# Compressed branch of the prompt group: both key heads in one product, and the waits, masks, gates and exponentials around it reordered

## The chip, the core and the metric

The kernel runs on one core of one Trainium2 chip. The metric is device time in microseconds (us) of one execution; the figure of a kernel is the median of its runs. The engines are named as the profile names them: PE (TensorE, matrix products, with PEld for its weight loads), DVE (VectorE), ACT (ScalarE), POOL (GpSimd) and SP (the queue that issues most transfers). PE writes only into PSUM, eight banks of 512 numbers on each of 128 partitions; DVE and ACT read it from there.

## The reference, cut to what matters

One inference step of a two-layer decoder for a prompt group (512 tokens) and a sample group (8 sequences of 4 tokens). The part in question lies in layer 0, in the sparse attention of the prompt: the compressed branch. Keys and values are averaged over 31 overlapping blocks of 32 tokens and go through a small linear map per key head; the queries attend to these 31 blocks, and a sigmoid gate scales the result.

```python
kcmp, vcmp = compress_kv(kc, vc, w_ck, w_cv)          # 31 compressed blocks, 2 key heads of 64
cmp_end = jnp.arange(kcmp.shape[1]) * 16 + 31
o_cmp, p_cmp = gqa_attend(q, kcmp, vcmp, cmp_end[None, :] <= qpos[:, None])
...
o_nsa = gate[..., 0:1] * o_cmp + gate[..., 1:2] * o_slc + gate[..., 2:3] * o_win
```

`gqa_attend` masks the scores, takes the softmax over the blocks, sets masked entries to 0 and multiplies by the values. There are 8 query heads, 4 on each of 2 key heads; a query row is 64 wide.

## The kernel before, in words

Every engine has its own program, written out by hand in the order in which it runs; the engines are held together by semaphores only. There is no planner: an instruction that waits holds everything behind it on its engine.

The stretch around the change is the end of the first stage. The list `FIRST` gives the order of that stage's accumulators for PE and for ACT alike: 15 blocks of the input projection ("in"), with the compressed caches of the 8 samples ("mean" and "cmp") threaded between them, and at its end "cmp 6", "mean 7", "pool 0" to "pool 3", "cmp 7". Four accumulators of two PSUM banks each take turns: "mean 7" has banks 4 and 5, "pool 0" banks 6 and 7, "pool 1" banks 0 and 1.

Right after "cmp 6" PE runs `prompt_inputs` (its products go through the helper at L1694, its transposes stand at L1855 to L1860): the compressed keys into bank 0, the compressed values into bank 5, transposes of values and gates into banks 1 to 4, then the scores of all queries against the compressed keys into banks 6 and 7, and at last the gates of the sample group (bank 0). Each key head is 64 rows of `kcp`, so a score product has 64 contraction rows and 32 columns: 4 query chunks x 2 key heads x 4 query tiles make 32 products. The semaphore `prep_pe` counts these steps: 6 is the scores, 7 the gates. PE then waits for `pc_dve` 1 before "mean 7".

DVE follows: for both halves it masks and sums the sample group's gates (L1314, L1315), adds the block mask to the scores while it takes them out of PSUM into `pcm` (L1319), raises `pc_dve` to 1, takes the row minimum and subtracts it (L1329, L1330; `pc_dve` 2), waits for the exponential, sums it, inverts the sum, multiplies by the gates in 8 operations (L1339), by `anyblock` (L1341; zero for the first 31 queries), and scales `pcm` (L1342; `pc_dve` 3).

ACT empties "mean 7" (L804), "pool 0" (L854), takes the exponential of `pcm` (L860), and empties the rest (L854, L848, L849). Behind that it copies the turned probabilities (L865) and takes a small exponential of 8 columns for the second layer (L892), ahead of the prompt's attention.

PE, behind "cmp 7", waits until the last four accumulators of `FIRST` are empty, computes the first two score tiles of the prompt's attention, and turns `pcm` (`pc_turn`, L1917). With that the loop over 32 units of the prompt's attention begins (scores L1694, exponential L875, transposes L1942), and the sample group's attention and the dense layers come behind it.

Of the kernel before, what the change touches and what calls it, by code (L numbers as in the profile page):

```python
# [30 lines left out]
ALU = mybir.AluOpType  # L31
# [3 lines left out]
P = 128  # L35
# [244 lines left out]
def decoder_step(nc, a, w, o):  # L280

    with ExitStack() as ctx:
# [13 lines left out]
        def S(name):  # L296

            if name not in sems:
                sems[name] = ctx.enter_context(nc.semaphore(name))
            return sems[name]  # L300
# [28 lines left out]
        def C(name):  # L329
            at, n = CONST[name]  # L330
            return cst[:, at:at + n]
# [45 lines left out]
        convp = small[:, 192:216].rearrange("p (c t) -> p c t", c=8)  # L377
        kcp = small[:, 256:288]
        gpr = small[:, 288:384].rearrange("p (q n) -> p q n", q=4)
# [294 lines left out]
        def _(act):  # L674
# [140 lines left out]
            def prompt_inputs():  # L815
                act.wait_ge(S("prep_dve"), 1)
                act.wait_ge(S("prep_pe"), 1)
                act.activation(kcp, ps[:, 0, 0:32], ACT.Copy).then_inc(S("prep_ready"), 1)
                act.wait_ge(S("prep_pe"), 2)
# [11 lines left out]
            for kind, k in FIRST:  # L831
# [24 lines left out]
                if (kind, k) == ("cmp", 6):  # L856
                    prompt_inputs()
                elif (kind, k) == ("pool", 0):
                    act.wait_ge(S("pc_dve"), 2)
                    act.activation(pcm, pcm, ACT.Exp, scale=-1.0).then_inc(S("pc_exp"), 1)  # L860
# [29 lines left out]

            act.wait_ge(S("sp_abs"), 1)
            act.activation(spb[:, 16:24], spb[:, 24:32], ACT.Exp, scale=-1.0).then_inc(S("sp_exp"), 1)  # L892
            for u in range(34):
# [241 lines left out]
        def _(dve):  # L1135
# [117 lines left out]
            def small_inputs():  # L1253
                acc_emptied(dve, ACC["in", VCM])
                dve.wait_ge(S("pool_set"), 3)
                for g in range(2):
                    rows = slice(64 * g, 64 * g + 64)
                    for c in range(4):
                        dve.tensor_scalar(qbd[rows, :].rearrange("p (b g c t) -> p b g c t", g=2, c=4, t=4)[:, :, g, c, :],
                                          sample(big[rows, Q + c, TP:T]), -1.0 / SC, None, ALU.mult)  # L1260
                dve.memset(mv4, 0.0)
                dve.memset(vnew, 0.0)
                dve.memset(mp, 0.0)
# [46 lines left out]


            for hb in range(2):
                dve.wait_ge(S("prep_pe"), 7)
                link(dve.tensor_tensor(grw, ps[:, 0, 64 + 32 * hb:88 + 32 * hb], C("headmask"), ALU.mult))  # L1314
                link(dve.tensor_reduce(grow[:, hb, :], grw.rearrange("p (h r) -> p r h", r=3), AXX, ALU.add))  # L1315

            dve.wait_ge(S("prep_pe"), 6)
            for k in range(2):
                last = dve.tensor_tensor(pcm[:, 512 * k:512 * k + 512].rearrange("p (h n) -> p h n", h=4),  # L1319
                                         ps[:, 6 + k, :].rearrange("p (h n) -> p h n", h=4),  # L1320
                                         C("cmpbias").unsqueeze(1).to_broadcast([P, 4, P]), ALU.add)
            link(last)
            dve.sem_inc(S("pc_dve"), 1)
# [5 lines left out]
            link(dve.tensor_reduce(pcs[:, 0, :], pc3, AXX, ALU.min))  # L1329
            dve.tensor_tensor(pc3, pc3, over(pcs[:, 0, :]), ALU.subtract).then_inc(S("pc_dve"), 1)  # L1330
            dve.wait_ge(S("pc_exp"), 1)
            link(dve.tensor_reduce(pcs[:, 1, :], pc3, AXX, ALU.add))
            link(dve.reciprocal(pcs[:, 2, :], pcs[:, 1, :]))
            dve.wait_ge(S("gates_ready"), 2)
            r4 = pcs[:, 2, :].rearrange("p (h q) -> p h q", q=4)
            gv = gpr.rearrange("p q (g c r) -> p g c r q", g=2, c=4)
            for c in range(4):
                for g in range(2):
                    last = dve.tensor_tensor(r4[:, 4 * g + c, :], r4[:, 4 * g + c, :], gv[:, g, c, 0, :], ALU.mult)  # L1339
            link(last)  # L1340
            link(dve.tensor_scalar(r4[:, :, 0], r4[:, :, 0], C("anyblock"), None, ALU.mult))  # L1341
            dve.tensor_tensor(pc3, pc3, over(pcs[:, 2, :]), ALU.mult).then_inc(S("pc_dve"), 1)  # L1342
# [347 lines left out]
        def _(pe):  # L1690
# [154 lines left out]
            def prompt_inputs():  # L1845
# [16 lines left out]
                pe.wait_ge(S("prep_ready"), 1)  # L1862
                for u in range(32):
                    c, g, qt = u // 8, u // 4 % 2, u % 4
                    rows = slice(64 * g, 64 * g + 64)

                    at = (4 * c + qt) * 32
                    last = mm(ps[:, 6 + g, at:at + 32], big[rows, Q + c, qt * P:qt * P + P],
                              kcp[rows, :], True, True)
                last.then_inc(S("prep_pe"), 1)  # L1870
# [6 lines left out]
                pe.wait_ge(S("gates_ready"), 2)  # L1877
                pe.wait_ge(S("pc_dve"), 1)

            for kind, k in FIRST:  # L1880
                g = ACC[kind, k]
                pa, pb = 2 * (g % 4), 2 * (g % 4) + 1
                acc_free(pe, g)
                if kind == "in":
                    last = plain(g, WSEG["w_in"][0] + k, h, 8, 0, KC, None if k else "h_ready")
# [28 lines left out]
            def pc_turn():  # L1914
                pe.wait_ge(S("pc_dve"), 3)
                for hd in range(8):
                    last = pe.transpose(ps[:, 4 + hd // 4, (hd % 4) * P:(hd % 4) * P + P], pcm[:, hd * P:hd * P + P], ident)  # L1917
                    if hd % 4 == 3:
                        last.then_inc(S("prep_pe"), 1)
# [464 lines left out]
```

## Time and profile before

| | us |
|---|---|
| median of 3 runs | 1878.0 (1877.51 to 1881.91) |
| the profiled execution's own time | 1877.96 |
| its span, first to last instruction | 1876.0 |
| PE busy | 1778.1 (95%) |
| DVE busy | 928.8 (50%) |
| ACT busy | 689.2 (37%) |
| mean granted clock of TensorE | 0.982 |

The busy shares are means over the span. Which engine ends last in a stretch is read from the chain of waits, which is followed back from the last instruction. "Issue" in it is time in which an engine waited for nothing that the profile shows. The granted clock is a share of TensorE's full speed: 1.00 is 2.4 GHz and 0.50 is 1.2 GHz. The records of PE are modelled at their ends, and one fp32 product is two records.

### The profile page before, as it was taken

What the parts mean: (1) busy time and instruction counts of PE and PEld (TensorE: products, weight loads), DVE (VectorE), ACT (ScalarE), POOL (GpSimd) and SP (SyncE); (2) the same over time, 40 slices, a digit from 0 to 9 for tenths busy, and PEclk for the clock granted to TensorE, in tenths of its full rate; (3) what the DMA queues carried; (4) which work ended last, traced back from release to release, by engine and by line L of the source; (5) the groups of instructions that cost most, each with busy time, mean ns of one, the idle gap of its engine ahead of it and who ended that gap; (6) DMA issues with size and microseconds to landing.
All of it is one profiled execution on the core that took longest, in us unless ns stands there. A gap on an engine that the chain in (4) does not pass through costs nothing.

```text
span 1876.0 us, 32164 instructions
## 1 busy us (share of the span) xinstructions
PE 1778.1 (95%) x13639; PEld 1628.3 (87%) x13639; DVE 928.8 (50%) x1360; ACT 689.2 (37%) x1158; POOL 207.4 (11%) x195
## 2 busy tenths in 40 slices
PE   5998988889999999999999998999999999999996
PEld 4786655688968999999999988898869999999996
DVE  5895865438342644444212857646333644444213
ACT  2113754556244522222222437545244422222221
POOL 2441013122011000000000010213001000000000
PEclk9998999999999999999999999899999999999998
DMA  6896228835452122222223222436522222222221
GB/s 252 345 389 244 94 85 344 339 113 185 157 243 65 53 86 89 89 89 83 88 82 96 62 82 91 158 123 225 191 112 80 68 90 84 84 89 87 85 90 67
DMA packets 61736, 256.98 MB, mean 137 GB/s; under 512 B 11280, under 2 KB 11680, under 8 KB 47984
## 3 DMA queue, kind: packets, MB, share of 16 engines
q1 hardware_dynamic: 42528, 141.96, 23.1%
q0 software_dynamic: 14528, 105.18, 13.9%
q10 hardware_dynamic: 4576, 8.34, 1.3%
q8 instruction: 79, 1.29, 0.3%
q14 instruction: 25, 0.20, 0.0%
HBM read 247.12 MB, written 12.68 MB: 138 GB/s over the span
## 4 chain that ended last, share of the span: by engine, by line
PE 85%; DVE 6%; ACT 3%; DMA 3%; issue 1%; POOL 1%; SPq 0%; DVEq 0%; ACTq 0%; POOLq 0%
PE ps L1694 82%; PE ps L2029 2%; PE ps L1942 1%; DVE wring_r L1226 1%; DMA work<-in_memv 1%; ACT whi_r L732 1%; DMA mc<-in_cmpv,idx 1%; DVE work L1179 1%; ACT work L932 1%; DMA big<-in_mem 1%; DVE x L1184 1%; DMA cst<-in_const 1%; DVE mc L1655 1%; DMA mc<-in_slck,idx 0%; DVE rinv L1163 0%
## 5 line engine op out<-in xcount | busy, mean ns | idle before, releaser
L1694 PE MATMUL ps<-work_r,whi_r 128*128 128x272 f32 x4352 | 755.4, 290 | 15.9 <-DVE wring_r L1226 7.9
L1694 PEld LDWEIGHTS ps<-work_r,whi_r 128*128 128x128 f32 x4352 | 628.1, 189 | 27.5 <-issue 11.8
L732 ACT ACTIVATE whi_r<-wring 128x1024 fp32r<-128x1024 f32 (+1 forms) x232 | 242.4, 1045 | 781.3 <-PE ps L1694 780.1
L1694 PE MATMUL ps<-work_r,wring_r 128*128 128x272 f32 x2432 | 508.5, 290 | 0.0
L1226 DVE TENSOR_TENSOR wring_r<-wring,whi_r 128x1024 fp32r<-128x1024 f32 (+1 forms) x232 | 281.2, 1212 | 419.3 <-ACT whi_r L732 419.2
L1694 PEld LDWEIGHTS ps<-work_r,wring_r 128*128 128x128 f32 x2432 | 383.6, 190 | 0.0
L1694 PE MATMUL ps<-mc_r,whi_r 128*128 128x272 f32 x1216 | 246.7, 288 | 0.0
L610 POOL TENSOR_TENSOR sums<-sums 128x544 f32<-128x544 f32 (+1 forms) x60 | 83.5, 1392 | 1089.1 <-ACT sums L686 1087.6
L1694 PE MATMUL ps<-big_r,whi_r 128*128 128x272 f32 (+1 forms) x960 | 193.9, 287 | 0.0
L1694 PEld LDWEIGHTS ps<-mc_r,whi_r 128*128 128x128 f32 x1216 | 189.3, 188 | 0.2
L1694 PEld LDWEIGHTS ps<-big_r,whi_r 128*128 128x128 f32 x960 | 151.4, 189 | 0.6 <-DVE wring_r L1226 0.4
L1694 PE MATMUL ps<-mc_r,wring_r 128*128 128x272 f32 x704 | 147.7, 288 | 0.0
L1694 PE MATMUL ps<-work,wring 128*128 128x272 f32 x480 | 115.7, 401 | 6.7 <-DVE work L1174 6.7
L1694 PEld LDWEIGHTS ps<-work,wring 128*128 128x128 f32 x480 | 92.3, 195 | 26.1 <-issue 7.3
L1694 PEld LDWEIGHTS ps<-mc_r,wring_r 128*128 128x128 f32 x704 | 110.6, 189 | 0.0
L1573 DVE TENSOR_TENSOR kstore<-ps,rinv 128x544 f32<-128x544 f32 x44 | 31.9, 724 | 153.8 <-PE ps L1694 153.8
L1568 DVE TENSOR_TENSOR big<-ps,rinv 128x544 f32 (+1 forms) x44 | 31.9, 724 | 112.1 <-PE ps L1694 112.1
L1694 PE MATMUL ps<-sums,cst 128*128 128x272 f32 (+1 forms) x176 | 49.9, 414 | 22.4 <-DMA cst<-in_const 14.2
L1694 PE MATMUL ps<-work,big 128*64 128x128 f32 (+3 forms) x552 | 56.2, 330 | 4.0 <-ACT work L885 3.7
L804 ACT ACTIVATE big<-ps 128x544 f32<-128x544 f32 (+1 forms) x23 | 14.2, 616 | 123.3 <-PE ps L1694 123.3
L1694 PEld LDWEIGHTS ps<-sums,cst 128*128 128x128 f32 x176 | 32.3, 199 | 28.9 <-DMA cst<-in_const 14.2
L1694 PEld LDWEIGHTS ps<-work,big 128*64 128x64 f32 (+2 forms) x552 | 33.3, 135 | 23.5 <-ACT work L885 17.8
(319 smaller groups left out, 1963.2 us busy)
## 6 DMA issues: line engine op xcount, KB each, us to landing
wring<-w_ffn SPq DMA_DIRECT2D x88, 512.0 KB, 3.6
wring<-w_down SPq DMA_DIRECT2D x32, 512.0 KB, 3.6
mc<-in_memk POOLq DMA_DIRECT2D x12, 1024.0 KB, 9.1
wring<-w_w_out SPq DMA_DIRECT2D x16, 512.0 KB, 4.1
wring<-w_mk SPq DMA_DIRECT2D x16, 512.0 KB, 3.6
wring<-w_mv SPq DMA_DIRECT2D x16, 512.0 KB, 3.7
wring<-w_xq SPq DMA_DIRECT2D x16, 512.0 KB, 3.7
wring<-w_xo SPq DMA_DIRECT2D x16, 512.0 KB, 3.6
```

The lines of the kernel that those rows point to most:

```text
L610: pool.tensor_tensor(ssum[:, 0:wd], sq[:, 0, 0:wd] if c == 1 else ssum[:, 0:wd], sq[:, c % 2, 0:wd], ALU.add).then_inc(S("sq_summed"), 1)
L732: act.activation(dst, src, ACT.Copy).then_inc(S("w_hi"), 1)
L932: act.activation(piece, piece, ACT.Exp, bias=sst[:, 3 * hb + 2, 1:2], scale=SC, accum_out=sxs[:, k:k + 1]).then_inc(S("sx_exp"), 1)
L1179: dve.tensor_tensor(y[:, c, :], y[:, c, :], rinv[:, :], ALU.mult).then_inc(S("y_scaled"), 1)
L1184: dve.tensor_tensor(x[:, c, :], x[:, c, :], y[:, c, :], ALU.add).then_inc(S("x_ready"), 1)
L1226: dve.tensor_tensor(lo, src, F(hi), ALU.subtract).then_inc(S("w_lo"), 1)
L1568: dve.tensor_tensor(halves(hid[j]), accp[g % 4], halves(rinv[:, :]), ALU.mult).then_inc(drained[g % 4], 1)
L1573: dve.tensor_tensor(halves(uprow[:, j, :]), accp[g % 4], halves(rinv[:, :]), ALU.mult).then_inc(drained[g % 4], 1)
L1655: link(dve.tensor_tensor_scan(mix[:, m, 0:TP], big[:, m, 0:TP], big[:, 8 + m, 0:TP], 0.0, ALU.mult, ALU.add))
L1694: return pe.matmul(out, lhsT, rhs, start=start, stop=stop, **kw)
L1942: last = pe.transpose(ps[:, 4 + g, k * P:k * P + P], pp[:, u % 2, g, k * P:k * P + P], ident)
L2029: last = pe.transpose(ps[:, j, r * P:r * P + P], kt_[:, at:at + P], ident)
```

## The change

The compressed keys are laid out block by block: head 0 in rows 0 to 63 and columns 0 to 31, head 1 in rows 64 to 127 and columns 32 to 63, zeros elsewhere (DVE clears the tile first, ACT fills it with two copies instead of one). One product with 128 contraction rows and 64 columns then gives both heads; its output goes to two runs of 32 columns in one bank. 16 products take the place of 32, and the scores lie in PSUM by (chunk, head) in another order, which the mask addition undoes. PE's wait for `pc_dve` 1 moves from before "mean 7" to before "pool 0", and "pool 1" waits for `pc_dve` 2; DVE adds the block masks first and handles the sample gates behind them, so that `pc_dve` counts one step more. The `anyblock` factor goes onto the gates, ahead of DVE's wait for the exponential, and one multiplication takes the place of the 8. ACT takes the small exponential (L892 before) between emptying "mean 7" and "pool 0".

```diff
-        kcp = small[:, 256:288]
+        kcp = small[:, 512:576]
...
-                act.activation(kcp, ps[:, 0, 0:32], ACT.Copy).then_inc(S("prep_ready"), 1)
+                act.activation(kcp[0:64, 0:32], ps[0:64, 0, 0:32], ACT.Copy)
+                act.activation(kcp[64:P, 32:64], ps[64:P, 0, 0:32], ACT.Copy).then_inc(S("prep_ready"), 1)
...
+                elif (kind, k) == ("mean", 7):
+                    act.wait_ge(S("sp_abs"), 1)
+                    act.activation(spb[:, 16:24], spb[:, 24:32], ACT.Exp, scale=-1.0).then_inc(S("sp_exp"), 1)
                 elif (kind, k) == ("pool", 0):
-                    act.wait_ge(S("pc_dve"), 2)
+                    act.wait_ge(S("pc_dve"), 3)
                     act.activation(pcm, pcm, ACT.Exp, scale=-1.0).then_inc(S("pc_exp"), 1)
...
-            act.wait_ge(S("sp_abs"), 1)
-            act.activation(spb[:, 16:24], spb[:, 24:32], ACT.Exp, scale=-1.0).then_inc(S("sp_exp"), 1)
...
                 dve.memset(mv4, 0.0)
+                dve.memset(kcp, 0.0)
...
+            dve.wait_ge(S("prep_pe"), 6)
+            pc4 = pcm.rearrange("p (g k c n) -> p k g c n", g=2, k=2, c=2)
+            for k in range(2):
+                last = dve.tensor_tensor(pc4[:, k], ps[:, 6 + k, :].rearrange("p (g c n) -> p g c n", g=2, c=2),
+                                         C("cmpbias").unsqueeze(1).unsqueeze(1).to_broadcast([P, 2, 2, P]), ALU.add)
+            link(last)
+            dve.sem_inc(S("pc_dve"), 1)
             for hb in range(2):
                 dve.wait_ge(S("prep_pe"), 7)
                 link(dve.tensor_tensor(grw, ps[:, 0, 64 + 32 * hb:88 + 32 * hb], C("headmask"), ALU.mult))
                 link(dve.tensor_reduce(grow[:, hb, :], grw.rearrange("p (h r) -> p r h", r=3), AXX, ALU.add))
-
-            dve.wait_ge(S("prep_pe"), 6)
-            for k in range(2):
-                last = dve.tensor_tensor(pcm[:, 512 * k:512 * k + 512].rearrange("p (h n) -> p h n", h=4),
-                                         ps[:, 6 + k, :].rearrange("p (h n) -> p h n", h=4),
-                                         C("cmpbias").unsqueeze(1).to_broadcast([P, 4, P]), ALU.add)
-            link(last)
             dve.sem_inc(S("pc_dve"), 1)
...
             dve.tensor_tensor(pc3, pc3, over(pcs[:, 0, :]), ALU.subtract).then_inc(S("pc_dve"), 1)
+            dve.wait_ge(S("gates_ready"), 2)
+            gcmp = gpr.rearrange("p q (h r) -> p h q r", r=3)[:, :, :, 0]
+            link(dve.tensor_scalar(gcmp[:, :, 0], gcmp[:, :, 0], C("anyblock"), None, ALU.mult))
             dve.wait_ge(S("pc_exp"), 1)
             link(dve.tensor_reduce(pcs[:, 1, :], pc3, AXX, ALU.add))
             link(dve.reciprocal(pcs[:, 2, :], pcs[:, 1, :]))
-            dve.wait_ge(S("gates_ready"), 2)
             r4 = pcs[:, 2, :].rearrange("p (h q) -> p h q", q=4)
-            gv = gpr.rearrange("p q (g c r) -> p g c r q", g=2, c=4)
-            for c in range(4):
-                for g in range(2):
-                    last = dve.tensor_tensor(r4[:, 4 * g + c, :], r4[:, 4 * g + c, :], gv[:, g, c, 0, :], ALU.mult)
-            link(last)
-            link(dve.tensor_scalar(r4[:, :, 0], r4[:, :, 0], C("anyblock"), None, ALU.mult))
+            link(dve.tensor_tensor(r4, r4, gcmp, ALU.mult))
...
-                for u in range(32):
-                    c, g, qt = u // 8, u // 4 % 2, u % 4
-                    rows = slice(64 * g, 64 * g + 64)
-
-                    at = (4 * c + qt) * 32
-                    last = mm(ps[:, 6 + g, at:at + 32], big[rows, Q + c, qt * P:qt * P + P],
-                              kcp[rows, :], True, True)
+                for u in range(16):
+                    c, qt = u // 4, u % 4
+                    at = (4 * (c % 2) + qt) * 32
+                    last = mm(ps[:, 6 + c // 2, :].rearrange("p (g n) -> p g n", g=2)[:, :, at:at + 32],
+                              big[:, Q + c, qt * P:qt * P + P], kcp.rearrange("p (g n) -> p g n", g=2), True, True)
...
                 pe.wait_ge(S("prep_ready"), 5)
                 pe.wait_ge(S("gates_ready"), 2)
-                pe.wait_ge(S("pc_dve"), 1)
...
                 acc_free(pe, g)
+                if kind == "pool" and k < 2:
+                    pe.wait_ge(S("pc_dve"), k + 1)
...
             def pc_turn():
-                pe.wait_ge(S("pc_dve"), 3)
+                pe.wait_ge(S("pc_dve"), 4)
```

## Rows read from the trace of the kernel before

**Rows 1.** The page: its head, and the chain's share of the span by engine.
```profile
span 1876.0 us, 32164 instructions
PE 85%; DVE 6%; ACT 3%; DMA 3%; issue 1%; POOL 1%; SPq 0%; DVEq 0%; ACTq 0%; POOLq 0%
```

**Rows 2.** Chain of waits in order of time: start, duration (us), what.
```profile
164.55 2.54 issue
...
171.73 1.28 ACT L860
...
173.03 1.07 ACT work L860
...
175.76 0.70 DVE rinv L1339 x8
...
178.03 1.87 PE ps L1917 x8
...
180.52 0.10 ACT spb L892
...
311.35 7.89 DMA mc<-in_slck,idx
```

**Rows 3.** Timeline of PE: start, duration (us), line, operation, tiles, stationary and moving shapes.
```profile
156.37 1.04 PE L1855 MATMUL ps<-cst,big 128*128 128x128 f32 x8
...
158.10 5.48 PE L1694 MATMUL ps<-small,big 64*128 64x32 f32 x64
163.51 1.04 PE L1694 MATMUL ps<-small,cst 32*128 32x24 f32 x4
167.09 2.06 PE L1694 MATMUL ps<-cst,big 128*128 128x128 f32 x8 [2.54 <-issue]
168.94 5.04 PE L1694 MATMUL ps<-mc,work 128*128 128x272 f32 x16
...
176.59 0.71 PE L1694 MATMUL ps<-big 64*128 64x128 f32 x8 [1.74 <-ACT vstore L849]
```

**Rows 4.** Windows: stretch, length, busy PE, PEld, DVE, ACT, POOL (records), granted clock, DMA.
```profile
155.51:156.53 1.02, 1.02 (x11) 1.02 (x11) 0.00 (x0) 0.20 (x1) 0.86 (x1) 1.00 1.03 434
...
158.17:161.14 2.97, 2.97 (x48) 2.97 (x49) 0.00 (x0) 1.97 (x4) 0.00 (x0) 1.00 1.03 423
161.14:163.55 2.41, 2.41 (x21) 2.35 (x19) 0.00 (x0) 0.00 (x0) 0.00 (x0) 0.50 0.98 415
...
171.00:172.00 1.00, 1.00 (x5) 0.77 (x5) 0.00 (x0) 0.98 (x2) 0.00 (x0) 0.81 0.00 0
...
178.00:179.00 1.00, 0.97 (x5) 0.97 (x6) 0.96 (x3) 0.00 (x0) 0.00 (x0) 0.60 0.00 0
...
185.00:186.00 1.00, 1.00 (x8) 0.52 (x8) 0.96 (x3) 0.41 (x3) 0.00 (x0) 0.99 0.00 0
```

**Rows 5.** Timeline of DVE; in brackets the idle time before and its releaser.
```profile
164.66 0.18 DVE L1314 TENSOR_TENSOR rinv<-ps,cst 128x24 f32<-128x24 f32 x1 [13.29 <-PE ps L1694]
...
165.53 1.29 DVE L1319 TENSOR_TENSOR work<-ps,cst 128x512 f32<-128x512 f32 x2
...
168.21 1.23 DVE L1330 TENSOR_TENSOR work<-work,rinv 128x1024 f32<-128x1024 f32 x1
174.12 1.22 DVE L1332 TENSOR_REDUCE rinv<-work 128x32 f32<-128x1024 f32 x1 [4.68 <-ACT work L860]
...
176.49 0.23 DVE L1341 TENSOR_SCALAR rinv<-rinv,cst 128x8 f32<-128x8 f32 x1
```

**Rows 6.** Timeline of ACT, with the same columns.
```profile
159.98 0.22 ACT L828 ACTIVATE small<-ps 128x96 f32<-128x96 f32 x1
169.19 0.60 ACT L804 ACTIVATE big<-ps 128x512 f32<-128x512 f32 x1 [8.99 <-PE ps L1694]
171.00 0.71 ACT L854 ACTIVATE mc<-ps,par 128x544 f32<-128x544 f32 x1 [1.22 <-PE ps L1694]
...
173.99 1.91 ACT L854 ACTIVATE mc<-ps,par 128x544 f32<-128x544 f32 x3
```

## The prediction

> **What bounds the kernel now.** I read the page first: PE is busy for 95% of the span and 85% of the chain that ended last lies on it [rows 1]. So a gain needs either less work on PE or a stretch in which PE waits. The chain in order of time shows such a stretch: from 164.55 to 178.03 us it leaves PE's short products, goes through DVE, ACT and DVE again, and comes back to PE only with `pc_turn` [rows 2]. The timelines of PE, DVE and ACT [rows 3, 5, 6] give the order inside it:
>
> - PE computes the 32 score products (64 records) from 158.10 to 163.51, then the sample gates, and stops.
> - DVE, idle for 13.29 us until 164.66, masks the sample gates before it adds the block masks at 165.53. Only then may PE go on: "mean 7" at 167.09, after 2.54 us without work.
> - ACT can empty "pool 0" at 171.00 at the earliest, loads a function table at 171.73 and takes the exponential from 173.03 to 174.10. DVE had its subtraction ready at 169.44 (168.21 + 1.23) and idles for 4.68 us.
> - DVE sums, inverts, multiplies and scales from 174.12; PE turns the result from 178.03.
>
> So the late wait is ACT's place in the queue behind "pool 0", which is late because PE stopped before "mean 7". The attention behind 178.03 is a loop over PE, ACT and DVE that starts with this result.
>
> **The change, step by step.** All times are those of the profiled execution (1877.96 us; its span is 1876.0, and the median of the runs is 1878.0, so a shift inside the span is taken off 1878.0 as it stands).
>
> *Products.* At the full clock 48 records took 2.97 us, 0.062 each, with the weight loads busy throughout; at half clock 21 took 2.41 [rows 4]. 32 records with twice the moving columns replace 64. If weights stay the limit, a record keeps 0.062: 2.0 us. The other end is the 128x128 products at 155.51 [rows 4]: 1.02 us for the 8 records of that kind, 0.128 each, or 4.1 us. I take 0.07, near the first, because the weight load has the same 128 columns: 2.2 us, so the scores end at 160.35 in place of 163.51, all of it ahead of the point (161.14) where the clock fell.
>
> *ACT's second copy of the keys and DVE's clearing of the tile.* The copy is one more small operation, at most 0.22 like the other small one at 159.98 [rows 6]. It runs under PE's transposes; its effect is that the gates come about 0.1 later, at 160.3, just before PE asks for them. The clearing is one operation in DVE's queue ahead of a stretch with 13.29 us idle [rows 5]: nothing. Without that cover it would cost about the same 0.2.
>
> *DVE's order.* The masks can be added 0.1 after the products end (as DVE started 0.1 after the gates' end at 164.55): 160.45. The addition takes 1.29, the four gate operations 0.87 (164.66 to 165.53), minimum and subtraction with their gaps 2.62 (166.82 to 169.44) [rows 5]. The other access pattern of the addition could at worst double its 1.29; I take it as equal, as the elements are the same. DVE is ready at 165.3, 4.1 us earlier.
>
> *Waits on PE.* "Mean 7" now follows the sample gates directly, at about 161.0. "Pool 0" waits for the masks (161.75) and "pool 1" for the gates (162.7); PE is still busy with the accumulator before in both cases, so these waits hold nothing. What was queued behind the old wait (five more accumulators) starts 6 us earlier.
>
> *ACT's order.* "Mean 7" took 2.06 at half clock [rows 3], about half of that at full clock. Emptying it takes 0.60, the table load 1.28, the small exponential with its gaps about 0.2, emptying "pool 0" 0.71 [rows 2, 6]. At full clock ACT is through at 164.85 and the exponential waits for DVE (165.3); at half clock "mean 7" ends near 163.2 and ACT is through at 166.05. The exponential takes 1.07 and ends at 166.4 or 167.1, where it ended at 174.10. I take 166.8, a gain of 7.3. The load is not removed: it is moved to where DVE is still at work. "Pool 0" is emptied up to 1.5 us later for it, and nobody waits: the accumulator that needs those banks is "cmp 7", three accumulators on.
>
> The load began 0.02 behind the emptying of "pool 0" and the exponential stands right at its end, so a switch cost 1.28 here [rows 2, 6]. The Trainium skill (ScalarE: Activation LUTs, What ACT_TABLE_LOAD costs) adds a drain of about 1.38 us to each load, which speaks against a load ahead of "pool 0": by that the sum would be about 1.4 smaller, 6.6 instead of 8.0.
>
> *Gates in one operation.* From 174.12 to 178.03 DVE's tail took 3.91. The eight multiplications (0.70) become one and the `anyblock` factor (0.23) moves under the wait for the exponential, which shrinks from 4.68 to about 1.3 but still covers it. One operation of the kind of that factor stays, so 0.7 goes: 3.2, and DVE ends at 170.0. Now ACT and PE are late as well: behind the exponential ACT empties "pool 1" to "pool 3" (1.91 less 0.1 of overlap), 0.69 later PE starts its first two score tiles (175.90 to 176.59), which take 0.71 [rows 3, 6]: 3.2 too. So the turn starts at 170.1 instead of 178.03: 7.9 us.
>
> *The small exponential* leaves the head of the attention: 0.10 [rows 2].
>
> *Clock.* The turn ran at half clock: 1.87 for 8 transposes [rows 2], 1.04 with its pipeline end for 8 at 156.37 [rows 3]. The clock fell there (0.60 at 178.00) after PE had mostly paused since 174.85, and was back by 185.0 (0.99) [rows 4]. A similar pause stays, so I carry this over at 0, with bounds of 1.0 gained (the turn at full clock) and 1.5 lost (a half-clock stretch some 3 us longer on a busy PE).
>
> Sum: 7.9 + 0.1 = 8.0 us, hence **1870.0 us**. Its own range is 1867.5 to 1872.0 (exponential 0.3 earlier or later, clock +1.0 to -1.5, and a little for later clock falls that meet other work).
>
> **Rivals.**
>
> 1. *The products don't get faster.* Their output goes to two separate runs of one bank, and no product of the trace of before does that. If they took as long as before (5.4 us, 3.2 more than I took), all that follows would come 3.2 later: gain 4.8, 1873.2 us. For it: nothing in the rows; against it: only the weights limited the old ones. PSUM — Partial Sum Buffer, Specifications, in the Trainium skill says that any access pattern that isn't contiguous slows matmuls significantly; no run here shows it yet. Chance 0.08.
>
> 2. *PE becomes the bound.* The clock fell at 161.14 with PE at work on small records and came back at 171.2, about 4 us after "mean 7" began [rows 4]. If it stays down until "cmp 7", the 16 pool records take 7.8 us (5.04 measured, of which 2.2 at half clock: 2.8 + 1.1 at full, twice that at half), from 163.0 to 170.8; "cmp 7" twice its 0.87, the copies 0.7, the score tiles 1.4: the turn at 174.7, a gain of 3.3 and 1874.6 us. Against it: the dense products now come without a pause, and such a stretch brought the clock back before. Chance 0.08.
>
> 3. *Slower: half clock through the attention.* The half-clock stretch at its head was 6.8 us. PE is busy there for whole microseconds [rows 4], so each added microsecond at half speed costs about 0.5. From a stretch of 23 us on the 8.0 are eaten; at 30 us it would be 11.6 lost, 1881.6 us. Against it: the same work brought the clock back once. Chance 0.03.
>
> 4. *The time is given back to a transfer.* The chain holds gathers of 7.89 us at 311.35 [rows 2]; if such transfers ran on their own schedule, nothing would be gained: 1878 us. Against it: the places they fill are freed by PE's later work, so their issue moves with it. Chance 0.04.
>
> **How the numbers follow.** The forecast has 0.77. A measurement of this kernel can tell about 0.3%, 5.6 us, from no change; so faster means under 1872.4. Of the forecast's 0.77 some 0.05 lie above that, nearly all of rivals 1, 2 and 4 count as no change: faster 0.74, same 0.23, slower 0.03. The range from 1866.5 to 1873.5 takes in the forecast and the first rival.
>
> **What would show it.** PE's score products: 32 records in about 2.2 us from 158.1, and "mean 7" right behind the gates at about 161 with no pause of 2.54. On DVE the mask addition stands before the gates, and its wait for the exponential is 1 to 2 us. On ACT the table load stands before the emptying of "pool 0", and the exponential of `pcm` ends at 166.4 to 167.1 with no load in front. The turn starts near 170. The attention keeps its length from there, and everything behind it comes 8 us earlier. The forecast is wrong if the products take over 4 us, if PE reaches "cmp 7" after 170, or if the shift at the turn is larger than at the end of the span.

## The result, and the profile after

The changed kernel takes 1874.55 us, the median of 17 runs (1870.2 to 1880.02), beside 1880.07 us for 17 runs of the kernel before on the same chip (1875.81 to 1885.26). The ratio is 0.9978 with a 95% interval of 0.9968 to 0.9988: 4.1 us won (2.3 to 6.0; the two medians alone lie 5.5 apart), half of the 8.0 forecast. The interval leaves out 1, but the gain is below the 5.6 us that the prediction set as its bound for calling a kernel faster. The forecast of 1870.0 and its range of 1866.5 to 1873.5 missed the time.

The profiled execution took 1874.0 us. Its page, head and the chain's shares by engine, beside [rows 1]:

```profile
span 1872.2 us, 32095 instructions
PE 85%; DVE 6%; ACT 3%; DMA 3%; issue 1%; POOL 1%; SPq 0%; DVEq 0%; ACTq 0%; POOLq 0%
```

The chain's shares are the same to a per cent; 3.8 us of span are too little to show there. The chain of waits after, in order of time (start, duration, what), beside [rows 2]:

```profile
154.74 1.35 PE ps L1694 x10
...
157.73 3.53 PE ps L1694 x32
161.31 0.04 issue
161.36 1.30 DVE work L1318 x2
...
165.03 1.23 DVE work L1333
166.29 1.06 ACT work L864
167.45 1.23 DVE rinv L1338
...
170.62 1.75 PE ps L1916 x8
...
187.64 0.49 ACT work L889
...
303.90 8.64 DMA mc<-in_slck,idx
...
312.58 4.53 PE ps L2028 x20
```

The late wait is gone: the chain runs from the score products straight into DVE's mask addition and on to the exponential, and the pause of 2.54 us and the table load have left it. The turn starts at 170.62 in place of 178.03. Three rows of this chain serve as marks in every trace below: the first product of `prompt_inputs` (154.74 here; over all traces it lies between 153.4 and 159.8, kernels with the same work ahead of it included, so distances count from it), the turn, and ACT's first copy of the attention's turned probabilities that lies on the chain (187.64; it is the same copy, the twelfth, in every trace). The same marks in the kernel before, and its 20 transposes behind the second gather:

```profile
155.18 1.35 PE ps L1694 x10
...
195.14 0.49 ACT work L885
...
319.28 2.40 PE ps L2029 x20
```

From the first product to the turn it was 178.03 - 155.18 = 22.85 us and is 15.88: 6.97 won. At the copy it is 39.96 against 32.90: 7.06. But the 20 transposes behind the gather, 2.40 before, take 4.53, and the spans differ by 3.8. So in these two traces the lead is made as designed, nearly at the size forecast, and then in part lost at places far behind the change.

PE's timeline after, beside [rows 3], shows the products and what follows them without a pause:

```profile
157.56 3.68 PE L1694 MATMUL ps<-small,big 128*128 128x64 f32 x32
161.18 0.62 PE L1694 MATMUL ps<-small,cst 32*128 32x24 f32 x4
161.73 1.16 PE L1694 MATMUL ps<-cst,big 128*128 128x128 f32 x8
162.80 3.97 PE L1694 MATMUL ps<-mc,work 128*128 128x272 f32 x16
...
169.85 0.72 PE L1694 MATMUL ps<-big 64*128 64x128 f32 x8 [2.20 <-ACT vstore L850]
```

DVE and ACT after, beside [rows 5] and [rows 6]; in brackets the idle time before and its releaser:

```profile
161.36 1.29 DVE L1318 TENSOR_TENSOR work<-ps,cst 128x512 f32<-128x512 f32 x2 [11.05 <-PE ps L1694]
...
167.45 1.22 DVE L1338 TENSOR_REDUCE rinv<-work 128x32 f32<-128x1024 f32 x1 [1.05 <-ACT work L864]
...
169.09 0.21 DVE L1341 TENSOR_TENSOR rinv<-rinv,small 128x32 f32<-128x32 f32 x1
```

```profile
163.54 1.28 ACT L861 ACT_TABLE_LOAD   x1
164.83 0.21 ACT L861 ACTIVATE spb<-spb 128x8 f32<-128x8 f32 x1
164.95 0.70 ACT L855 ACTIVATE mc<-ps,par 128x544 f32<-128x544 f32 x1
166.29 1.06 ACT L864 ACTIVATE work<-work 128x1024 f32<-128x1024 f32 x1 [0.64 <-DVE work L1333]
```

DVE's wait for the exponential shrank from 4.68 to 1.05. ACT is through at 165.65 and waits 0.64 for DVE: DVE's path decides, as forecast at full clock. The windows after (length, busy PE, PEld, DVE, ACT, POOL, granted clock, DMA), beside [rows 4]:

```profile
159.00:161.00 2.00, 2.00 (x21) 2.00 (x19) 0.00 (x0) 0.75 (x3) 0.00 (x0) 1.00 1.01 418
...
168.00:170.00 2.00, 0.15 (x2) 0.18 (x4) 1.90 (x4) 1.70 (x4) 0.00 (x0) 1.00 0.06 25
170.00:172.00 2.00, 1.95 (x16) 1.71 (x16) 1.93 (x5) 0.46 (x1) 0.00 (x0) 0.73 0.00 0
172.00:174.00 2.00, 0.62 (x4) 0.26 (x4) 0.40 (x3) 1.74 (x9) 0.00 (x0) 0.50 0.00 0
174.00:176.00 2.00, 2.00 (x8) 1.02 (x10) 1.48 (x4) 0.88 (x5) 0.00 (x0) 0.50 0.00 0
```

The clock holds through the products, where it had fallen before at 161.14, and falls at the turn, behind two microseconds in which PE worked for 0.15.

### The profile page after: what moved, and what is told of

Its sections match the earlier page's. It is cut to its first block, busy times and chain, and to the rows that moved or that the text cites. A ratio compares the mean times of both kernels' runs of the same rounds, so it can differ in the third digit from the quotient of the medians.

```text
span 1872.2 us, 32095 instructions
## 1 busy us (share of the span) xinstructions
PE 1776.2 (95%) x13607; PEld 1627.4 (87%) x13607; DVE 927.1 (50%) x1354; ACT 689.5 (37%) x1159; POOL 206.3 (11%) x195
## 4 chain that ended last, share of the span: by engine, by line
PE 85%; DVE 6%; ACT 3%; DMA 3%; issue 1%; POOL 1%; SPq 0%; DVEq 0%; ACTq 0%; POOLq 0%
PE ps L1694 82%; PE ps L2028 2%; PE ps L1941 1%; DVE wring_r L1228 1%; DMA work<-in_memv 1%; ACT whi_r L732 1%; DVE work L1181 1%; DMA mc<-in_cmpv,idx 1%; ACT work L934 1%; DVE x L1186 1%; DMA big<-in_mem 1%; DMA cst<-in_const 1%; DVE mc L1655 1%; DMA mc<-in_slck,idx 0%; DVE rinv L1165 0%
```

## The experiments

The theory from these two traces: the turn is earlier as built, and the rest is lost where PE waits and the clock falls behind the wait. The rivals: one part of the change gives less than thought, or the profiled execution of before flattered it.

**Each half, the change again, and warm products at the gather.** The first is the kernel before with only the products merged, the second the changed kernel with the old products:

```
 products_only:      before + kcp in two blocks + 16 products with 64 columns
 all_but_products:   after, kcp and the 32 products as before
 warm_gather:  after, + if hb and not k:          # ahead of k_turn(1, 0)
               +     for _ in range(12): mm(ps[:, 0, 0:P], C("ones"), C("ones"), True, True)
```

> The kernel before with the merged products alone (and the mask addition that undoes their order); waits, DVE's order, gates and the small exponential as before. Theory C (clock): merging saves hardly any work. In the changed kernel a record of the merged product took 0.111 us, 32 of them 3.55; in the kernel before the records of the two key heads ran in pairs, 8 in 0.473 us, so 64 would take 3.8 at full clock. What the merge gives is that the clock stays at 1.00 past 161 us; so the scores end about 1.9 us earlier, the sample gates take 0.6 instead of 1.05, the turn of the probabilities comes 2 to 5 us earlier counted from the first product of this part (22.85 before), and the whole is 0.5 to 4 us faster. Theory W (work): half the products, so the scores take about 3.5 whatever the clock is; then the clock falls near 161 as before, and the turn comes 1.9 us earlier at most.

> The changed kernel with the 32 products of the kernel before and their layout; waits, order of DVE, gates and small exponential as changed. Theory C: the clock falls in the score products again (5.4 us for 64 records), mean 7 follows at half clock, and the turn comes about 4 us earlier than in the kernel before (22.85 us after the first product of this part) instead of 7.0; the whole is 2 to 3 us slower than the changed kernel. Rival: the order alone gives all of the gain, the turn comes 7 us earlier and the whole equals the changed kernel within 1 us.

> The changed kernel once more, for a second trace beside its first. Theory G (chance at the gather): the 3 to 4 us that the first trace loses between 311 and 323 us, where PE waits for the gathered keys of the second half of the sample group and the clock falls to 0.50 behind it, come from where the clock happens to fall; in a second trace the fall may be missing, and then the lead of 7 to 8 us from the turn lasts to the end. Theory S (system): the earlier start puts the gather into a busier queue or always lets the clock fall there; then the second trace shows the fall at the same wait and the lead behind it is 4 to 5 us again. Time by both: 4 to 6 us below the kernel before.

> The changed kernel with 12 products more (ones by ones into a bank that is free) on PE just before it waits for the gathered keys of the second half of the sample group: 24 records of about 0.11 us, 2.6 us of a wait of 3 to 4.6 us. If the fall of the clock behind that wait costs the 2.4 us that the first trace of the changed kernel shows (20 transposes in 4.53 instead of 2.40), the clock stays at 1.00 there and the time is 1 to 3 us below the changed kernel. If the gather alone sets the end, or the fall is rare, the time is the same within 1 us.

Ratios to the kernel before, run beside them: products_only 0.9999 (0.9985 to 1.0014), all_but_products 0.9961 (0.9946 to 0.9976), the change again 0.9970 (0.9958 to 0.9982), warm_gather 0.9960 (0.9945 to 0.9976). The merged products, alone, bring nothing that can be measured (the interval leaves 2.8 us either way), against the 0.5 to 4 us expected by theory C. The other edits without them bring no less than the whole, as the rival had it. The second trace of the change shows the fall of the clock behind the gather again, which is theory S. The 12 products of ones kept the clock up there (2.40 for the transposes), but their gain over the change alone is within the intervals. Chain of products_only, then of all_but_products:

```profile
157.70 1.35 PE ps L1696 x10
...
178.25 0.67 PE ps L1917 x4
...
193.57 0.49 ACT work L886
```

```profile
155.64 1.35 PE ps L1692 x10
...
172.53 0.60 PE ps L1916 x4
...
187.69 0.49 ACT work L888
...
311.93 2.40 PE ps L2028 x20
```

With the old products the turn comes after 16.89 us, 1.0 later than after the change, and yet the copy after 32.05, 0.85 earlier than in the first trace of after, for from turn to copy it is 15.16 here and 17.02 there. What differs between turn and copy is the clock. With the old products it fell behind them already, for 3.4 us from 164.5 on, and was back before the turn, while after the change it held until the turn and fell there. The same two microseconds in all_but_products, beside 0.50 after the change:

```profile
172.00:174.00 2.00, 1.55 (x16) 1.19 (x14) 1.86 (x5) 0.85 (x2) 0.00 (x0) 1.00 0.04 8
```

So in these two traces a microsecond won at the turn was paid for behind it.

**A warm PE at three waits.** warm_both puts 26 products of ones where PE waits: 8 behind "pool 1"'s banks coming free, 6 behind the turn, and the 12 of warm_gather. all_but_warm has the same 26 and the old products; before_warm has them in the kernel before; before_again is the kernel before for a second trace.

> The changed kernel with products of ones by ones where PE waits anyway: 8 between the emptying of pool 1 and the first score tiles of the attention (1.8 us of the 2.2 that PE idles there), 6 behind the turn (1.3 of 1.4), 12 ahead of the second gather wait. Theory G: half-clock stretches at the attention's head (6.8 and 10.2 us in the two traces of the changed kernel) and behind the gather (6.8 and 3.4) eat the lead; without both the lead at the turn (7.0 us counted from the first product of this part) arrives whole: 7 to 10 us below the kernel before, and 1 to 2 below the variant with the gather alone. Rival: the head is a chain of latencies of PE, ACT and DVE, where the clock of PE hardly counts; then it equals the variant with the gather alone within 1 us, or is slower by the products that come in the way.

> The same three groups of products of ones in the changed kernel that keeps the 32 products of the kernel before. Theory C: with the clock up, 64 records in pairs take 3.8 to 4.3 us and 32 merged ones 3.6; so merging is worth 0.2 to 0.9 us, and this variant is slower than the merged one by no more than that. Rival: the merged products keep the clock up and are worth 2 us or more.

> The kernel before once more, for a second trace. If what the first trace of it has ahead of the others between 540 and 560 us (all four other traces lose 0.7 to 2.2 us of their lead against it there, at the transfers of the cross attention) is chance, the second trace lags the first by about that there. If it is of the changed kernel, the two traces of the kernel before agree there within 0.3 us. Turn 22 to 23.5 us after the first product of this part, with the scores in 4.3 to 5.4 us as the clock falls.

> The kernel before with the same three groups of products of ones as the changed kernel had. Theory T (tied to the change): the kernel before showed no fall of the clock behind the second gather in three traces of its timing, so there is nothing to win there; the head of its attention had 6.8 us at half clock in one trace and 3.4 in the other, so 0 to 2 us are won in all, while the changed kernel won 3 to 4. Rival (the fall can come in any kernel): the same 3 to 4 us are won, and the products of ones are worth the same in both, which leaves the difference of the two kernels at their warm versions at the 4 to 6 us that it has without.

Ratios: warm_both 0.9949 (0.9933 to 0.9965; 1870.93 beside 1881.3 us), all_but_warm 0.9973 (0.9957 to 0.9989), before_warm 1.0001 (0.9988 to 1.0013). With work that computes nothing, warm_both wins 4 to 5 us more than the change as it stands, if the middles are taken (0.9949 against 0.9970 and 0.9978; the first pair's intervals overlap; the medians differ by 3.3 to 3.6). The kernel before wins nothing by it that can be measured, as theory T had it, and neither does the changed order with the old products (0.9973 against 0.9961). warm_both has the lowest ratio of all, but its interval overlaps with that of warm_gather (0.9960; medians 1870.93 and 1871.10), so what the 14 products at the attention's head add to the 12 at the gather is not shown in the time.

all_but_warm missed its theory: it was to lie at most 0.9 us behind warm_both and lies 4.5 us behind by the ratios. The rival, merged products that keep the clock up and are worth 2 us or more, has this pair of traces on its side: in all_but_warm the clock fell inside the old products, at 165.6,

```profile
162.67 5.63 PE L1692 MATMUL ps<-small,big 64*128 64x32 f32 x64
```

and the turn came after 19.12 us, 3.15 later than in warm_both. Not all of that is the clock: PE was so late there that it had no wait left, and its first 8 products of ones (1.95 us on the timeline) stood in the way of the turn. The clock fell 5 to 9 us behind the first product in all seven traces with the old products; in the nine traces with the merged ones and no wait of PE ahead of "mean 7" it held until 0.4 us before the turn or longer. warm_both's chain:

```profile
155.10 1.35 PE ps L1694 x10
...
171.07 0.60 PE ps L1919 x4
...
186.22 0.49 ACT work L889
```

Copy after 31.12 us, of which 15.15 from turn to copy: the attention's head at full clock, with the turn where the change put it. before_again, a single execution of 1872.37 us and so below the changed kernel's median, was the surprise (chain):

```profile
154.97 1.35 PE ps L1694 x10
...
176.31 0.67 PE ps L1917 x4
...
192.65 0.49 ACT work L885
```

Its turn comes after 21.34 us, not 22.85: the products ran at full clock to their end (4.39 on the timeline in place of the 5.48 of [rows 3]), and the clock fell behind them. So 1.5 of the 6.97 us belong to one execution of the kernel before. Between 540 and 560 us, which its expectation names, the second trace of before keeps with the first within 0.2 us and the third loses 0.5, while the three traces of the change lose 0.7 to 1.7 there (timed by the same operations of ACT); what causes that is open.

**Why the merged products are not twice as fast.** halves_apart is the kernel before with the products of one key head first and those of the other behind them, so that neighbours use the same 64 rows of the array.

```
-                    c, g, qt = u // 8, u // 4 % 2, u % 4
+                    g, c, qt = u // 16, u // 4 % 4, u % 4
```

> The kernel before with its 32 score products in another order: all 16 of the first key head (rows 0 to 63), then all 16 of the second, in place of four and four by turns. In the trace of before the first records, all of one head, came every 0.111 us, and as soon as the other head's followed, 8 came in 0.473 us with starts 6 to 27 ns apart. Theory P (pairs): records of the two halves of the rows run side by side; apart, they cannot, but for the boundary: 64 records take up to 7.1 us at full clock, more where the clock falls. Rival L: a load of 64 rows simply takes half the time; then they take the same 3.8 to 5.4 us as before.

One line of PE's timeline of halves_apart (a single execution, 1887.81 us), and the same products of all_but_products, at full clock throughout, which take the heads in turn by fours:

```profile
158.40 10.90 PE L1694 MATMUL ps<-small,big 64*128 64x32 f32 x64
```

```profile
158.56 4.39 PE L1692 MATMUL ps<-small,big 64*128 64x32 f32 x64
```

The same 64 records take 10.90 instead of 4.39 us, as theory P had it; they take more than its 7.1 because the clock fell among them. The single records of halves_apart start 0.111 us apart at full clock and 0.213 at half; in the kernel before, once both heads were in flight, they started in pairs, 8 in 0.473 us, 0.059 each. Records on different halves of the rows ran side by side there. A merged record, with 128 rows and 64 moving columns, starts 0.111 behind the last one, as a record of one head with 64 rows and 32 columns does. So 32 merged ones need 3.55 us and 64 paired ones 3.8: merging two products that already overlap saves little on the products themselves. On the timelines it is 3.68 against 4.39. The Trainium skill (TensorE: Matmul & The Clock Gate, Part 3: Packing small matmuls — row/col tiling) has this as a rule: products on different row groups of the array run concurrently. The runs agree, 0.059 against 0.111.

**One part undone at a time.** All four are the changed kernel: the products' output in one run of columns (the mask addition then needs 4 operations), the small exponential behind "pool 3" again, the old wait of PE ahead of "mean 7", and the 8 gate multiplications behind the exponential.

```
one_run_out: -  mm(ps[:, 6 + c // 2, :].rearrange("p (g n) -> p g n", g=2)[:, :, at:at + 32], ...
             +  mm(ps[:, 6 + c // 2, at:at + 64], ...
exp_back:    the activation of spb[:, 16:24] ahead of the loop over u, as before
waits_back:  +  pe.wait_ge(S("pc_dve"), 2)      # at the end of prompt_inputs
             -  if kind == "pool" and k < 2: pe.wait_ge(S("pc_dve"), k + 1)
gates_back:  8 multiplications and the anyblock factor behind the reciprocal, as before
```

> The changed kernel with each merged product's 64 columns side by side in PSUM, one run in place of two; the mask addition puts them in order in 4 operations of 256 numbers instead of 2 of 512. If the two runs slow the write, the records come faster than every 0.111 us, down to 0.06, and the scores end up to 1.6 us earlier. If the load of 128 rows by 128 columns sets the pace (as with the 32 moving columns of the old products of one head, also 0.111), the scores take 3.61 us again; the turn comes 0 to 0.3 us later for the two more operations.

> The changed kernel with the small exponential back at the head of the attention. From the first product of this part to the turn the four traces of the changed order took 15.88 to 15.90 us. The table load then stands in front of the large exponential, behind the wait for the subtraction: the turn 1.2 to 1.4 us later, 17.1 to 17.3, and 0.1 more at the head. Rival: ACT loads the table as soon as it is idle, while it still waits for DVE; then the 0.64 us for which it idles now and the 1.5 us without the load hide it, and the turn stays at 15.9.

> The changed kernel with PE's wait for the masks and the sample gates back in front of mean 7. PE then starts mean 7 2 us later (after DVE's gates instead of right after its own), and ACT's way (emptying mean 7, table load, emptying pool 0) is late: 2.0 less the 0.64 that ACT idles now, so the turn 1.3 to 1.6 us later, 17.2 to 17.5; more, up to 2.5, if the pause lets the clock fall before mean 7.

> The changed kernel with the 8 gate multiplications and the factor for the first queries back behind the exponential. DVE's tail grows from 3.17 to 3.9 us: the turn 0.7 us later, 16.6. Rival: the emptying of pool 1 to cmp 7 and the first score tiles on PE end last (170.57 against DVE's 170.57 in the first trace of the changed kernel, a draw), and the turn moves by less than 0.3.

One execution each, too few to compare times (1874.43, 1875.38, 1873.5, 1876.81 us; before 1877.52); the traces are compared. From first product to turn, in place of 15.88: one_run_out 16.02, with the products at 3.68 on the timeline as in the change; exp_back 15.88; waits_back 18.19; gates_back 16.57. The lines behind that, of exp_back (ACT), waits_back (PE) and gates_back (DVE):

```profile
165.16 1.28 ACT L861 ACT_TABLE_LOAD   x1
166.73 1.06 ACT L861 ACTIVATE work<-work 128x1024 f32<-128x1024 f32 x1 [0.28 <-DVE work L1332]
```

```profile
165.36 2.06 PE L1694 MATMUL ps<-cst,big 128*128 128x128 f32 x8 [2.09 <-issue]
```

```profile
170.57 0.70 DVE L1342 TENSOR_TENSOR rinv<-rinv,small 128x4 f32<-128x4 f32 x8
```

The exponential's new place is worth nothing at the turn: left where it was, the load (165.16 to 166.44) runs while ACT waits for DVE, and the exponential still waits 0.28 behind it, the rival in its expectation. The waits on PE are worth 2.3 there, above the 1.3 to 1.6 expected and within the 2.5 for a fall of the clock in the pause, which came ("mean 7" took 2.06, and 1.16 after the change). The gates are worth 0.7, as expected. With the 1.0 of the products that is 4.0 of the 5.5 us that the turn comes earlier than in the two like traces of before; DVE's new order was not undone by itself, and the parts need not add up. But waits_back reaches the copy after 34.48 us (16.29 from turn to copy), within 0.1 us of three of the five traces with the changed kernel up to there: in those, the 2.3 do not outlive the attention's head.

**More traces of both kernels.** before_third and after_third are the two kernels once more; after_later is the changed kernel with 8 products of ones where the sample group begins, which put about 2 us of work more ahead of the second gather.

> The kernel before, a third trace. Theory T: no fall behind the second gather (near 317 us), as in the first two. Rival: a fall there, with 1.6 to 3.8 us lost against the first trace, as in the six traces of the changed order. From the first product of this part to the turn 21.3 (clock falls behind the scores) or 22.9 us (within them).

> The changed kernel, a third trace. Theory T: a fall behind the second gather again (near 311 to 316 us), 1.7 to 3.1 us of the lead lost between 305 and 325 us. Rival: no fall, the lead of about 7 us reaches 325 us whole. The turn 15.9 us after the first product of this part by both.

> The changed kernel with 8 products of ones ahead of the sample group's first products: PE comes 0 to 1.8 us later to the second gather, with the same work in between. If the fall there depends on where the wait lies against the clock's own rhythm, it can be missing here (lead lost between 305 and 325 us under 0.5 us); if it is tied to the changed order as such, it stands here too, with 1.6 us or more lost.

1877.57, 1874.48 and 1879.57 us, one execution each. Chain of before_third:

```profile
156.86 1.35 PE ps L1694 x10
...
178.21 0.67 PE ps L1917 x4
...
194.61 0.49 ACT work L885
...
318.77 4.05 PE ps L2029 x20
```

The marks of all these traces side by side, each the difference of two starts on the chain:

| trace | to the turn | turn to copy | to the copy | 20 transposes |
|---|---|---|---|---|
| before, before_again, before_third | 22.85, 21.34, 21.35 | 17.11, 16.34, 16.40 | 39.96, 37.68, 37.75 | 2.40, 2.40, 4.05 |
| after, after_again, after_third | 15.88 (all) | 17.02, 18.49, 18.54 | 32.90, 34.37, 34.42 | 4.53, 4.07, 3.86 |
| after_later | 15.88 | 18.50 | 34.38 | 4.53 |
| exp_back, gates_back | 15.88, 16.57 | 18.54, 18.39 | 34.42, 34.96 | 4.07, 4.07 |
| waits_back, one_run_out | 18.19, 16.02 | 16.29, 18.53 | 34.48, 34.55 | 3.97, 4.53 |
| products_only, all_but_products | 20.55, 16.89 | 15.32, 15.16 | 35.87, 32.05 | 2.41, 2.40 |
| before_warm, warm_gather | 21.36, 15.88 | 15.33, 16.97 | 36.69, 32.85 | 2.41, 2.40 |
| all_but_warm, warm_both | 19.12, 15.97 | 15.15, 15.15 | 34.27, 31.12 | 2.41, (one piece with products of ones) |
| halves_apart | 28.28 | 18.53 | 46.81 | 4.07 |

The first trace of the kernel before was the odd one of its three; the other two stand at 21.3. The changed kernel stands at 15.88 in all its traces (warm_gather is the changed kernel too up to the gather). The transposes behind the second gather ran at half clock for a part in all eight traces of the rows from after to one_run_out (merged products, changed order or most of it, no product of ones at the three waits), and in one of three of the kernel before. halves_apart, which has the old products and the old order, shows both the long way from turn to copy and the fall behind the gather, so neither is tied to the change alone. For before_third the rival came out, for after_third theory T. after_later's gather (308.78, 152.4 us behind its first product, where after has 149.2 and after_third 151.7) was no exception.

## Why the prediction was wrong, point by point

*The late wait, its removal and the order.* Held: all of PE's work up to "cmp 7" follows without the pause, DVE's masks stand first, the table load is off the chain, PE's new waits hold nothing.

*Products: a term mis-sized.* 32 records took 3.53 us on the chain, not 2.2. The 0.062 per record taken from [rows 4] was a mean over pairs that ran side by side, not the time of one record; one behind the other, they come every 0.111. That the weight load sets this pace is likely, as 64 or 128 rows and 32 or 64 moving columns give the same, but not shown by itself. The upper end of the bounds, 0.128, was nearer. This moved DVE's readiness by 1.4 and the turn by 1.0: 15.88 from the first product against 14.9 forecast (170.1 - 155.18); the forecast of the exponential had 0.4 in it for half clock on the way, which did not come. The prediction's first rival, output in two runs, was not the cause: one_run_out took as long. What PSUM — Partial Sum Buffer, Specifications, in the Trainium skill says of output that isn't contiguous does not show in these two runs of 32 columns.

*Exponential and tail.* ACT's table load cost 1.28 and the next operation started 0.01 behind it, so the drain that ScalarE: Activation LUTs (What ACT_TABLE_LOAD costs) in the Trainium skill adds does not show here. The load's new place was right in size and worth nothing at the turn: the alternative, a load under the wait for DVE, wasn't weighed. The tail took 170.57 - 167.35 = 3.2, as forecast.

*The clock, carried over at 0: the step that failed most.* Three things went into it. First, the working took its base from one trace in which the clock had fallen inside the products [rows 4] and cost 1.5 us that two other traces of the kernel before don't have: 5.5 of the 7.0 at the turn are the change's. Secondly, the attention's head runs longer at half clock after the change: 18.5 us from turn to copy in three traces of five (17.0 in the other two) against 16.4 in two of three before, and 15.2 with a clock that holds. Between the like traces that gives 2.1 back and leaves 3.3 at the copy (37.7 less 34.4). Before, in those two traces, the clock fell 4.6 us behind the start of the turn, for 3.4 us; after the change it fell within a microsecond of that start, right behind PE's pause, and stayed down for 6.8 to 10.2 us. One stretch of the head, in after_again and in before_again (length, busy PE, granted clock, DMA):

```profile
178.00:180.00 2.00, 2.00 (x11) 0.50 0.00 0
```

```profile
178.00:180.00 2.00, 1.07 (x6) 1.00 0.00 0
```

Thirdly, "everything behind it comes 8 us earlier" failed at the second gather: the 20 transposes behind the wait cost 1.5 to 2.1 more in the eight traces named above. The bounds of 1.0 and 1.5 on the clock covered one stretch, not these.

*Does it add up?* Only roughly. Forecast 7.9 at the turn, less 1.0 (products), less 1.5 (the odd trace), less 2.1 (attention's head): 3.3, as the copy has it in the like traces, beside a measured 4.1 (2.3 to 6.0). That the two lie so close is in part luck. With the transposes' 1.7 some 1.6 would be left, below the interval; and by the means of all traces the change leads by 4.7 at the copy (38.5 against 33.8, three traces and five), by 1.8 at the end of the 20 transposes (165.2 against 163.4 from the first product, three of each kernel) and by nothing at the end of the span (1718.3 in both). The three executions of before that were traced are quicker than their kernel mostly is (1872.37 to 1877.96 beside a median of 1880.07), and further ups and downs of 1 to 2 us lie behind the gather. So the runs settle the gain, and the traces settle the turn and the head; how much of the loss arose at which place behind that, they don't. The times point to the clock too: warm_both, whose head ran at full clock throughout, wins 9.6 us (6.6 to 12.6), where the change without products of ones wins 2.3 to 6.0 and, run again, 3.4 to 7.9. Why the clock falls behind the second gather in all eight traces named, and not in products_only and all_but_products, though PE stands still there about as long (2.5 us just ahead of the transposes in all_but_products, 1.9 to 3.1 in the eight), stays open.

*Rivals.* The second fell: "cmp 7" was reached at 166.6 at full clock. The third has the mechanism that ate part of the gain, at a far smaller price: the turn's half-clock stretch was 7 to 10 us long, not 23. The fourth fell: the gather starts 7.45 earlier (303.90 for 311.35) in the first pair of traces, so it moves with the work ahead of it. Two of the three conditions named for a wrong forecast did not occur (products over 4 us, "cmp 7" after 170); the third, a larger shift at the turn than at the end, did: 7.4 against 3.8.

## What to carry to other kernels

Before merging two small products, look at the starts of their records: if those on different rows start in pairs, the array does already what the merge would do, and what is left to win is small on the products themselves (here 0.7 us at full clock). Take the base of a sum from several traces where the clock changes inside the stretch, and give every wait on PE a price for the work behind it, for a fall of the clock behind a pause can give back part of what was won. Where PE waits anyway, products that compute nothing may be worth trying, with the kernel before as control, since they helped the changed kernel here, and not the kernel before nor the changed order with the old products.

## What the hardware showed that was not expected

- The order of neighbours on the array's rows is worth a factor of 2.5 on these products (10.90 against 4.39 us for 64 records). Part of it, from 0.111 to 0.213 us each, is the clock, which fell within the longer stretch; at full clock it would be some 7.1 us, an estimate from 64 times 0.111.
- ACT's table load can start while the activation behind it still waits for another engine: in exp_back it ended 0.28 us ahead of its exponential.
- Work that computes nothing, 26 products, won 4 to 5 us by the middles in the changed kernel (0.9949 against 0.9970 and 0.9978), and nothing measurable in the kernel before (1.0001) or in the changed order with the old products (0.9973 against 0.9961).
